# A six-layer forward pass on one core: the order of the first loads, of the input rounding and of the small set-up work is changed

**Trace summary.** One profiled execution on the slowest core, in us unless ns is written; L12 is line 12 of the kernel. 1 busy time (PEld: TensorE's weight loads), 2 busy tenths in 40 slices (PEclk: granted clock), 3 DMA queues, 4 the chain that ended last, 5 costly groups with the idle time before them and its releaser, 6 DMA issues.

```text
span 3799.0 us, 68704 instructions
## 1 busy us (share of the span) xinstructions
PE 3559.9 (94%) x28146; PEld 3461.7 (91%) x28146; DVE 2838.2 (75%) x4657; ACT 1911.3 (50%) x3032; POOL 553.0 (15%) x562
## 2 busy tenths in 40 slices
PE   7999999999999998999999998999999968999997
PEld 6999999988899998999999998889898957999996
DVE  6777687678787887876777787887878757666665
ACT  5555445555545685555555445554545434434342
POOL 1000012111013011131000111231313120000000
PEclk9999999999999999999999999999999978999998
DMA  5444455444465444554444564444444423455552
GB/s 206 179 179 165 178 234 210 181 178 178 181 264 200 174 168 182 233 210 181 178 178 167 193 241 184 159 145 164 147 159 152 156 89 122 184 212 188 212 188 89
DMA packets 93656, 682.78 MB, mean 180 GB/s; under 512 B 10400, under 2 KB 10528, under 8 KB 11168
## 3 DMA queue, kind: packets, MB, share of 16 engines
q1 hardware_dynamic: 92880, 676.75, 47.7%
q0 software_dynamic: 464, 1.64, 0.2%
HBM read 676.25 MB, written 2.10 MB: 179 GB/s over the span
## 4 chain that ended last, share of the span: by engine, by line
PE 46%; DVE 16%; ACT 6%; issue 3%; POOL 2%; POOLq 0%; DVEq 0%; ACTq 0%
PE g L398 14%; PE g L400 14%; PE g L399 14%; DVE w_lo L1394 4%; ACT w_hi L881 2%; POOL scratch L2195 2%; DVE scratch L1891 1%; DVE scratch L1427 1%; DVE vec L1854 1%; PE turn_bank L437 1%; PE norm_bank L411 1%; DVE rstd L1854 1%; ACT scratch L928 0%; ACT scratch L927 0%; DVE scratch L1899 0%
## 5 line engine op out<-in xcount | busy, mean ns | idle before, releaser
L1394 DVE TENSOR_TENSOR w_lo<-w_raw,w_hi 128x1024 fp32r<-128x1024 f32 x1088 | 1337.2, 1232 | 523.6 <-ACT w_hi L881 514.1
L881 ACT ACTIVATE w_hi<-w_raw 128x1024 fp32r<-128x1024 f32 x1088 | 1134.3, 1054 | 1091.6 <-PE g L400 997.7
L398 PE MATMUL g<-p_hi,w_hi 128*128 128x256 f32 x4624 | 1339.2, 290 | 41.4 <-DVE p_lo L1434 14.5
L399 PE MATMUL g<-p_lo,w_hi 128*128 128x256 f32 x4624 | 1314.4, 284 | 0.0
L400 PE MATMUL g<-p_hi,w_lo 128*128 128x256 f32 x4624 | 1314.2, 284 | 0.0
L398 PE MATMUL g<-q_hi,w_hi 128*128 128x256 f32 x3472 | 1005.3, 290 | 42.3 <-DVE q_lo L1981 14.8
L400 PE MATMUL g<-q_hi,w_lo 128*128 128x256 f32 x3472 | 988.4, 285 | 0.0
L399 PE MATMUL g<-q_lo,w_hi 128*128 128x256 f32 x3472 | 988.3, 285 | 0.0
L398 PEld LDWEIGHTS g<-p_hi,w_hi 128*128 128x128 f32 x4624 | 892.9, 193 | 54.5 <-DVE w_lo L1394 34.9
L399 PEld LDWEIGHTS g<-p_lo,w_hi 128*128 128x128 f32 x4624 | 893.8, 193 | 1.5
L400 PEld LDWEIGHTS g<-p_hi,w_lo 128*128 128x128 f32 x4624 | 893.1, 193 | 0.0
(11 more groups left out here) (390 smaller groups left out, 3845.8 us busy)
## 6 DMA issues: line engine op xcount, KB each, us to landing
w_raw<-in_slots SPq DMA_DIRECT2D x640, 1024.0 KB, 4.8
h<-in_x SPq DMA_DIRECT2D x1, 2048.0 KB, 11.2
out_h<-h SPq DMA_DIRECT2D x1, 2048.0 KB, 6.3
sq<-in_p POOLq DMA_DIRECT2D x4, 256.0 KB, 3.1
con<-in_consts SPq DMA_DIRECT2D x1, 878.0 KB, 4.9
scratch<-in_distance POOLq DMA_DIRECT2D x1, 576.0 KB, 4.3
vec<-in_vecs SPq DMA_DIRECT2D x1, 383.0 KB, 3.2
scratch<-in_positions SPq DMA_DIRECT2D x1, 128.0 KB, 6.8
```

What stands on the lines that cost most here:

```text
L398: pe.matmul(g, wh, hi[:, k], start=n == 0, stop=False)
L399: pe.matmul(g, wh, lo[:, k], start=False, stop=False)
L881: act.activation(w_hi[k % SPLIT][:, cols], raw[MAIN_AT[k] % RAW][:, cols], ACT.Copy).then_inc(hi_ready, 1)
L1394: dve.tensor_tensor(w_lo[k % SPLIT][:, cols], raw[MAIN_AT[k] % RAW][:, cols], w_hi[k % SPLIT][:, cols], SUB).then_inc(lo_ready, 1)
```

**Old kernel.**

| What | Value |
|---|---|
| Time, median of 3 runs | 3800.96 us (3800.62 to 3804.26) |
| Time of the profiled execution, and its span | 3800.79 us, 3799.0 us |
| TensorE busy over the span | 3559.9 us (94%) |
| VectorE, ScalarE, GpSimd busy | 2838.2 us (75%), 1911.3 us (50%), 553.0 us (15%) |
| One conversion of a half slot: ScalarE `w_hi`, VectorE `w_lo` | 1054 ns, 1232 ns (means) |
| The input's load `h<-in_x`, 2048 KB, from issue to landing | 11.2 us |
| The constants' load `con<-in_consts`, 878 KB | 4.9 us |
| The positions' load, 128 KB, issued third | 6.8 us |

**Computes.**

```python
def rms_norm(x, g):
    xf = x.astype(F32)
    y = xf * lax.rsqrt(jnp.mean(xf * xf, axis=-1, keepdims=True) + EPS)
    return (y * g.astype(F32)).astype(x.dtype)

def rope(x, positions):
    d = x.shape[-1]
    half = d // 2
    inv = ROPE_THETA ** (-jnp.arange(half, dtype=F32) / half)
    ang = positions.astype(F32)[..., None] * inv
    ...
    cos, sin = jnp.cos(ang), jnp.sin(ang)
    xf = x.astype(F32)
    x1, x2 = xf[..., :half], xf[..., half:]
    return jnp.concatenate([x1 * cos - x2 * sin, x2 * cos + x1 * sin], axis=-1).astype(x.dtype)

def diff_attention(xn, positions, w_in, q_gain, k_gain, lq1, lk1, lq2, lk2, sub_gain, w_out, layer_idx):
    ...
    u = xn @ w_in
    q, k, v, gate = jnp.split(u, 4, axis=-1)
    q = rope(rms_norm(q.reshape(B, S, H, 2, d), q_gain), positions)     # d = 128, H = 8
    k = rope(rms_norm(k.reshape(B, S, H, 2, d), k_gain), positions)
    ...
    lam_init = 0.8 - 0.6 * math.exp(-0.3 * layer_idx)
    lam = (jnp.exp(jnp.sum(lq1.astype(F32) * lk1.astype(F32)))
           - jnp.exp(jnp.sum(lq2.astype(F32) * lk2.astype(F32))) + lam_init)
    ...
    # scores, softmax, w = pr0 - lam * pr1, w @ v, rms_norm, silu(gate), @ w_out

def first_block(x, p, positions, norm_gain, ...):
    h = x
    for i in range(DEPTH):                      # DEPTH = 4
        xn = rms_norm(h, norm_gain[i])
        ...                                     # kind i % 3: diff_attention, mla, rglru_block
        h = h + m.astype(h.dtype)
        g = jax.nn.sigmoid((rms_norm(h, ple_norm[i]) @ ple_w_gate[i]).astype(F32))
        h = h + (g * (p[i] @ ple_w_proj[i]).astype(F32)).astype(h.dtype)
    return h
```

**Patch.** The positions and the last 92 columns of the constants are loaded first, then the vectors, then the input in four quarters with a semaphore each, then the first weight slot, and only then the remaining columns of the constants. Before the first tile only the first angle table is made. Each input tile is rounded as its quarter is there, ahead of the weights: the first weight slot is converted between input tiles 7 and 8, the second behind tile 15. The small sigmoid moves behind the rounding. The second angle table (range reduction on VectorE, then two sines on ScalarE between two loads of ScalarE's function table) and the lambdas' sum, exponentials and differences move into the first head, behind its tiles 0 to 4.

```diff
--- before.py
+++ after.py
@@ -220,8 +220,8 @@
     bO = ctx.enter_context(nc.psum_tensor("out_bank", [P, 512], F32))
 
 
-    small_in = sem("small_in")
-    h_in = sem("h_in")
+    pos_in, tail_in, vec_in, con_in = sem("pos_in"), sem("tail_in"), sem("vec_in"), sem("con_in")
+    h_in = [sem(f"h_in{n}") for n in range(4)]
     p_in = sem("p_in")
     landed = [sem(f"landed{n}") for n in range(RAW)]
     hi_ready, lo_ready = sem("hi_ready"), sem("lo_ready")
@@ -352,10 +352,12 @@
     @block.sync
     def _(sp):
         c = Steps(counts, "sp")
-        sp.dma_start(vec[:], t["vecs"]).then_inc(small_in, 16)
-        sp.dma_start(con[:], t["consts"]).then_inc(small_in, 16)
-        sp.dma_start(scratch[:, 0:SEQ].bitcast(I32), t["positions"].to_broadcast([P, SEQ])).then_inc(small_in, 16)
-        sp.dma_start(h[:], t["x"]).then_inc(h_in, 16)
+        small = CON["pick"]
+        sp.dma_start(scratch[:, 0:SEQ].bitcast(I32), t["positions"].to_broadcast([P, SEQ])).then_inc(pos_in, 16)
+        sp.dma_start(con[:, small:], t["consts"][:, small:]).then_inc(tail_in, 16)
+        sp.dma_start(vec[:], t["vecs"]).then_inc(vec_in, 16)
+        for n in range(4):
+            sp.dma_start(h[:, 4 * n:4 * n + 4], t["x"][:, 4 * n:4 * n + 4]).then_inc(h_in[n], 16)
         for n, (_, _, at) in enumerate(LOADS):
             if n >= RAW:
                 kind, k, _ = LOADS[n - RAW]
@@ -364,6 +366,8 @@
                 else:
                     sp.wait_ge(ada_used, k + 1)
             sp.dma_start(raw[n % RAW][:], t["slots"][at]).then_inc(landed[n % RAW], 16)
+            if n == 0:
+                sp.dma_start(con[:, 0:small], t["consts"][:, 0:small]).then_inc(con_in, 16)
 
         sp.wait_ge(out_ready, 1)
         sp.dma_start(t["out"], h[:]).then_inc(stored, 16)
@@ -527,8 +531,13 @@
         def a_head(hi, lo, prev, first, odd):
             for j in range(8):
                 square_tiles(hi, lo, arriving=DT if first and j == 0 else 0)
+                if c.k["slot"] == 1:
+                    pe.wait_ge(con_in, 16)
                 if first and j == 0:
                     model_norm()
+                if c.k["slot"] == 2:
+                    pe.wait_ge(lam_in, 1)
+                    pe.matmul(bS[0][:, 0:4], K("ones"), tiny[:, 0:4], start=True, stop=True).then_inc(lam_sum, 1)
                 if j in (1, 2, 3, 4):
                     norm(K("avg_128"), [sqh[:, (j - 1) % 2]], sq_head, c.next("sq_head"))
                 if j == 1 and prev:
@@ -844,8 +853,6 @@
             layer_norm()
 
 
-        pe.wait_ge(lam_in, 1)
-        pe.matmul(bS[0][:, 0:4], K("ones"), tiny[:, 0:4], start=True, stop=True).then_inc(lam_sum, 1)
         PQ = [(p_hi, p_lo), (q_hi, q_lo)]
         for layer in range(DEPTH):
             x, y = PQ[layer % 2], PQ[(layer + 1) % 2]
@@ -871,6 +878,14 @@
 
             act.wait_ge(sem_, value)
             act.sem_inc(act_passed, 1)
+
+        def trigonometry(sin, half):
+
+            act.preload_act_table(ACT.Sin)
+            act.wait_ge(trig_in, c.next("trig"))
+            link(act.activation(half[:], sin[:], ACT.Sin, scale=0.5))
+            act.activation(sin[:], sin[:], ACT.Sin).then_inc(trig_out, 1)
+            act.preload_act_table_set("natural_log_exp_and_others")
 
         def hi_ahead(half, ahead=2):
 
@@ -999,8 +1014,11 @@
                 tick(read=True)
                 if j < 4:
                     act.activation(sqh[:, j % 2], qs[:, j % 3], ACT.Square).then_inc(sq_head, 1)
-                if first and j == 0:
-                    pass
+                if c.k["slot"] == 2:
+                    trigonometry(sin_b, cos_b)
+                if c.k["slot"] == 3:
+                    act.wait_ge(lam_sum, 1)
+                    act.activation(tiny[:, 4:8], bS[0][:, 0:4], ACT.Exp).then_inc(lam_exp, 1)
                 if j in (1, 2, 3, 4):
                     factor(rsn[:, (j - 1) % 2])
                 if j == 1 and prev:
@@ -1338,33 +1356,21 @@
             layer_norm(1)
 
 
-        act.preload_act_table(ACT.Sin)
-        act.wait_ge(trig_in, 1)
-        for n, (sin, half) in enumerate(((sin_a, cos_a), (sin_b, cos_b))):
-            act.activation(half[:], sin[:], ACT.Sin, scale=0.5).then_inc(act_step, 1)
-            act.wait_ge(act_step, c.next("act"))
-            act.activation(sin[:], sin[:], ACT.Sin).then_inc(trig_out, 1)
-        act.preload_act_table_set("natural_log_exp_and_others")
-
-        b = tiny[:, 48:64]
+        trigonometry(sin_a, cos_a)
+        act.wait_ge(vec_in, 16)
+        act.wait_ge(tail_in, 16)
+        c.k["slot"] = 0
+        for n in range(DT):
+            tail(n, p_hi, V("norm_gain", n), h_in[n // 4], 16, n % 2)
+            if n == DT // 2 - 1:
+                hi_ahead(0, 1)
+                hi_ahead(1, 1)
+        hi_ahead(0, 2)
+        hi_ahead(1, 2)
         act.wait_ge(ada_in, 1)
-        link(act.activation(b, b, ACT.Exp, scale=-1.0))
-        link(act.activation(b, b, ACT.Ln, bias=1.0))
-        act.activation(b, b, ACT.Exp, scale=-1.0).then_inc(ada_z, 1)
-        act.wait_ge(lam_sum, 1)
-        act.activation(tiny[:, 4:8], bS[0][:, 0:4], ACT.Exp).then_inc(lam_exp, 1)
-        c.k["slot"] = 0
-        for ahead in (1, 2):
-            hi_ahead(0, ahead)
-            hi_ahead(1, ahead)
-        act.wait_ge(h_in, 16)
-
-        def start(i):
-            for j in range(4):
-                tail(i * 4 + j, p_hi, vec[:, bass.ds(i * 4 + (VEC["norm_gain"] + j), 1)], h_in, 16, j % 2)
-        start(0)
-        for i in range(1, 4):
-            start(i)
+        link(act.activation(c_silu, c_silu, ACT.Exp, scale=-1.0))
+        link(act.activation(c_silu, c_silu, ACT.Ln, bias=1.0))
+        act.activation(c_silu, c_silu, ACT.Exp, scale=-1.0).then_inc(ada_z, 1)
         PQ = [(p_hi, p_lo), (q_hi, q_lo)]
         for layer in range(DEPTH):
             x, y = PQ[layer % 2], PQ[(layer + 1) % 2]
@@ -1397,6 +1403,38 @@
 
             c.next("slot")
             lo_half(0)
+
+        def angle(dst, inv):
+
+            ang, n_ = cos_b[:], yo[:, 0:SEQ]
+            c1 = 6.28125
+            c2 = round((2 * math.pi - c1) * 2 ** 20) / 2 ** 20
+            c3 = 2 * math.pi - c1 - c2
+            big = 1.5 * 2 ** 23
+            link(dve.tensor_scalar(dst[:], ang, K(inv), None, MUL))
+            link(dve.tensor_scalar(n_, dst[:], 1 / (2 * math.pi), None, MUL))
+            link(dve.tensor_scalar(n_, n_, big, None, ADD))
+            link(dve.tensor_scalar(n_, n_, big, None, SUB))
+            for cc in (c1, c2, c3):
+                link(dve.scalar_tensor_tensor(dst[:], n_, -cc, dst[:], MUL, ADD))
+            dve.tensor_scalar(dst[:], dst[:], -3.1415925, 3.1415925, MAX, MIN).then_inc(trig_in, 1)
+
+        def cosine(cos):
+
+            dve.wait_ge(trig_out, c.next("trig"))
+            link(dve.tensor_tensor(cos[:], cos[:], cos[:], MUL))
+            link(dve.tensor_scalar(cos[:], cos[:], -2.0, 1.0, MUL, ADD))
+
+        def lambdas():
+
+            dve.wait_ge(lam_exp, 1)
+            for n, layer in enumerate((0, 3)):
+                init = 0.8 - 0.6 * math.exp(-0.3 * layer)
+                link(dve.tensor_tensor(lam[:, n:n + 1], tiny[:, 6 + n:7 + n], tiny[:, 4 + n:5 + n], SUB))
+                link(dve.tensor_scalar(lam[:, n:n + 1], lam[:, n:n + 1], init, None, SUB))
+                link(dve.tensor_scalar(tiny[:, 16 + 2 * n:18 + 2 * n],
+                                       vec[:, VEC["a_sub_norm"] + 2 * n:VEC["a_sub_norm"] + 2 * n + 2],
+                                       1.0 - init, None, MUL))
 
         def take(columns=False):
             if columns:
@@ -1542,6 +1580,12 @@
                     dst = gz[:, j - 6]
                 dve.tensor_tensor(dst, g, rstd[:], MUL).then_inc(tile_taken, 1)
                 lo_half(1)
+                if c.k["slot"] == 1:
+                    angle(sin_b, "inv_64")
+                if c.k["slot"] == 4:
+                    lambdas()
+                if c.k["slot"] == 5:
+                    cosine(cos_b)
                 if j in (2, 3, 4, 5):
 
                     n = j - 2
@@ -2102,54 +2146,31 @@
             layer_norm(1)
 
 
-        dve.wait_ge(small_in, 48)
-        ang, n_ = view(SEQ, SEQ), view(2 * SEQ, SEQ)
-        link(dve.tensor_copy(ang, scratch[:, 0:SEQ].bitcast(I32)))
-        c1 = 6.28125
-        c2 = round((2 * math.pi - c1) * 2 ** 20) / 2 ** 20
-        c3 = 2 * math.pi - c1 - c2
-        big = 1.5 * 2 ** 23
-        for dst, inv in ((sin_a, "inv_128"), (sin_b, "inv_64")):
-            link(dve.tensor_scalar(dst[:], ang, K(inv), None, MUL))
-            link(dve.tensor_scalar(n_, dst[:], 1 / (2 * math.pi), None, MUL))
-            link(dve.tensor_scalar(n_, n_, big, None, ADD))
-            link(dve.tensor_scalar(n_, n_, big, None, SUB))
-            for cc in (c1, c2, c3):
-                link(dve.scalar_tensor_tensor(dst[:], n_, -cc, dst[:], MUL, ADD))
-            link(dve.tensor_scalar(dst[:], dst[:], -3.1415925, 3.1415925, MAX, MIN))
-
+        dve.wait_ge(pos_in, 16)
```

(44 more changed lines are left out.)

**After the run.** The kernel needs nearly the same time, 0.36% less.

| | Before | After |
|---|---|---|
| Time, median of 7 runs | 3802.26 us (3800.62 to 3804.26) | 3789.77 us (3782.23 to 3791.35) |
| Ratio, 95% interval | | 0.9964 (0.9953 to 0.9976) |
| Profiled execution: time, span | 3800.79, 3799.0 us | 3790.03, 3788.2 us |
| VectorE's first cast | 8.44 us | 4.58 us |
| First product, tile 1, tile 2, tile 3 | 26.72, 39.96, 46.14, 52.32 us | 18.85, 28.16, 34.49, 42.45 us |

The account below looks back on a forecast made before the run. Bound at the start by the chain positions, angle tables, first weights, input rounding. Tile 1 9.5 to 11.5 us earlier, minus 2.7 us, gives 6.8 to 8.8 us won: 3793.2 us, range 3790.0 to 3797.5.

Parts of the forecast that it names:

- the likelier side: Whole kernel: faster by over 0.2%, chance 0.51, against 0.47 for within 0.2% and 0.02 for slower.
- an earlier start of tile 1: TensorE at the start: tile 1 starts 9.5 to 11.5 us earlier than 39.96 us.
- stalls in the first head: TensorE in the first head: 2.3 us of stall and 0.4 us for the lambda sum, 2.7 us lost.
- the length of tile 0: TensorE's first tile: 16 blocks of three products, 0.22 us apart, from about 19.4 us to 30 us.
- the likely case: TensorE's tile 0: all 16 blocks run at the slow early rate, 0.22 us between products, ending at 30 us.
- a branch at 28 us: TensorE's tile 0: it ends near 28 us if the faster rate, 0.12 us between products, comes sooner.
- The table in the first head: Behind tile 2: 3.4 us of ScalarE sines and table loads delay the factor TensorE's norm product needs; 2.3 us of stall.
- The lambda sum: First head: the lambda sum moved there costs 0.4 us.
- Late quarters: Input loads at the start: quarters of the input arrive late and half of the gain is lost.

Follow-up runs that it names:

- The two series of times: The changed kernel against the kernel before, measured twice: 3789.77 us, ratio 0.9964, and the same program once more, 3788.16 us, ratio 0.9965.
- the first pair of traces: One profiled execution each of the kernel before and the changed kernel, spans 3799.0 and 3788.2 us; a second changed trace spans 3787.5 us.

**Why the prediction was wrong.**

The forecast was 3793.2 us, 7.8 us less than 3800.96, with 3790.0 to 3797.5 as its range. The changed kernel took 3789.77 us against 3802.26 us before, ratio 0.9964 (0.9953 to 0.9976): faster, as the likelier side said, but by more than the range held. The cause that was forecast, an earlier start of tile 1 less stalls in the first head, is the one that the runs show, with sizes that were off. The step that failed is the length of tile 0: the forecast let all of its products start 0.22 us apart, to 30 us, and they did so only to about 23 us.

**The main cause.** TensorE's tile 1 starts at 28.16 instead of 39.96 us, and 9.87 us of that are left at the end of the first head. It takes two things together. The set-up is short: VectorE starts on the positions at 4.58 instead of 8.44 us, and only one angle table stands ahead of the input. (The small sigmoid and the lambdas, too, moved behind it; ScalarE took from 18.16 to 19.35 us for them in the kernel before, and no run put them back alone.) And ScalarE then rounds input tiles, which have landed, while the weight slots are still on their way. With the weights converted first, all else as changed, ScalarE stood 3.33 and 2.43 us for the slots (they come at 13.4 and 17.8 us), tile 1 started at 36.27 us, and 8.75 of the 9.87 us were lost, 8.11 of them before tile 1; the kernel took 3799.2 us, 0.9995 of the time before (0.9985 to 1.0004). With the new order alone in the kernel before, where ScalarE comes to the weights and the input only at 19.34 us, 1.97 us were won (0.9997, 0.9988 to 1.0006). The forecast's count used the new order without saying that the early start hangs on it.

**Tile 1, forecast 9.5 to 11.5 us earlier.** It was 11.80. The first product came at 18.85 us, against 19.4 forecast: VectorE's start of 4.5 us and ScalarE's of about 10 us were right to 0.2 us. The step that missed came next: the likely case had all 16 blocks of tile 0 at the slow rate, 0.22 us from product to product, to 30 us. The slow rate lasted from 18.85 to about 23 us only, and what tile 1 waited for was the second weight slot, converted behind the last input tile; its row shows 0.48 us of wait for `w_lo`. The forecast did have a branch at 28 us, but as the edge of its case and not as its middle. When the slow rate lasted to 25.0 us, in the kernel with the factor ahead of the sines, tile 1 started at 28.12 us all the same: up to that length the clock is not on the path. With the weights converted first it was: there the slow rate lasted to about 38 us, and tile 1 with its norm took 7.20 instead of 6.33 us.

**The table in the first head, forecast 2.3 us of stall.** The mechanism was right in each link: 3.4 us of sines and table loads on ScalarE ahead of a factor, and TensorE waiting for it behind tile 2. It cost 1.78 us, 0.5 less than counted: a term that was mis-sized. With the factor computed ahead of the sines the wait was gone and 1.82 us were won. With the second table ahead of the input again the kernel lost 1.15 us in all: the move saves 2.93 us and gives 1.78 back.

**The lambda sum, forecast 0.4 us.** It cost 0.15: tile 1 with its norm took 6.33 instead of 6.18 us.

**The loads.** Late quarters were named as the likelier disappointment. They did not come: ScalarE waited for no quarter. With the old order of loads the kernel lost 4.69 us, all of it by the positions, for which VectorE waited until 9.34 us; the whole input, in one load, was there in time, at 14.2 us, for ScalarE at 14.92. In the changed kernel ScalarE wants the input at 10.17 us, and whether it needs the quarters there no run shows.

**The sum and the range.** 11.80 - 1.78 - 0.15 = 9.87 us stand against 7.8 forecast, 2.1 us more: 1.3 from the start of tile 1 (against the middle of 9.5 to 11.5), 0.5 from the stall and 0.25 from the lambda sum. These terms alone would have kept the time in the range, 3800.96 - 9.87 = 3791.1 us. The two series of times show 12.5 and 12.8 us between the medians, with intervals that reach down to 9.1 and 8.4 us (0.9976 and 0.9978) and so hold 9.9. In the first pair of traces, the 9.87 us have become 8.12 by a conversion near 3640 us, and 10.76 by 3721 us. The last 2.6 us are from products that start 0.21 us apart for 6 us in the kernel before and 0.12 us apart in the changed one. The same 2.6 us came in all five traces of kernels with the second table in the first head, and in neither of the two others with it ahead of the input; that this is its cause is not shown. Single runs of the kernel before lay between 3794.2 and 3804.2 us in the later series. The forecast put such differences at nothing, and a range of 7.5 us around a gain of 8 had no room for them. Whether the change shifts those later stretches in the mean, by 2 or 3 us, stays open.

**What to carry to other kernels.**

Ahead of the first product, put each conversion at the time when its data lands, and price the order against the landing times: here an order that wins 2 us alone and a set-up that wins 1.1 us alone (3.7 us at tile 1, of which 2.6 are lost again in the first head) win 9.9 us together. When work is moved from the start into a running pipeline, look in that pipeline for the result of the same engine that another waits for, and put the moved work behind it; here the factor moved ahead of the sines gave 1.8 us. A gain at the start shows exactly in the trace at a marker behind it, while the total time carries later differences on top, here first 1.8 us less and then 2.6 us more.

**What the runs showed of the hardware.**

TensorE's rate at the start. The granted clock reads 1.00 throughout, but products start 0.21 to 0.22 us apart at first and 0.12 us later, which are the levels of 1.2 and 2.4 GHz. The slow rate lasted 11.3 us in the kernel before (26.72 to 37.99 us), where each block waited for its input, and 16 us with the weights converted first, where they waited in the same way. Where the first eight blocks came without a gap, it lasted 3 to 6 us: 4 in the changed kernel, 6 with the factor ahead. So the granted clock of the windows does not tell of the level in the first microseconds; the spacing does. The Trainium skill, page "TensorE: Matmul & The Clock Gate", section "Wait — 56ns, not 53.3ns?", has starts N / 1.2 GHz apart while the array is cold and N / 2.4 GHz + 2.5 ns once warm, by which 256 columns would be an estimated 213 and 109 ns apart; the traces agree for the first, and show 120 ns for the second.

Switches of ScalarE's table. The load took 1.28 us, and the sine that followed started 0.01 us behind it (37.72, then 39.01 us); the factor behind the second load likewise (39.89, then 41.19 us). The Trainium skill, page "ScalarE: Activation LUTs", section "What ACT_TABLE_LOAD costs", states 1283 ns and a drain of 1380 ns on top for every switch. The first agrees, the drain is not seen here: two switches and two sines took 41.19 - 37.72 = 3.47 us.

VectorE's `p_lo` took 0.48 to 0.96 us for one and the same shape, the median 0.95, and ScalarE, VectorE and GpSimd fell into one pace of 0.87 us for an input tile. This pace, 16 times over, is most of the path to tile 1. The view of the tile `p_lo` in the changed kernel, duration ns min/median/max:

```profile
L1472 DVE SCALAR_TENSOR_TENSOR p_lo<-h,vec,p_hi x16: 484/950/964, 10.8 to 26.0; 128x256 fp32r<-128x256 f32 x16
```

What doubles it was not tried.
